# Sample attention rebuilt in rows of (key head, head, token) inside a two-layer decoder step

**Profile.** How to read it: one execution, slowest core, us unless ns; L and a number is a source line. 1 busy time by engine, 2 the same in 40 slices (tenths; PEclk the granted TensorE clock), 3 DMA queues, 4 the chain that set the end, 5 groups by cost and what they waited for, 6 DMA issues and landing times.

```text
span 2792.4 us, 43858 instructions
## 1 busy us (share of the span) xinstructions
PE 2704.7 (97%) x17850; PEld 2673.5 (96%) x17850; DVE 1525.5 (55%) x2298; ACT 750.8 (27%) x1153; POOL 81.5 (3%) x61
## 2 busy tenths in 40 slices
PE   6999999999899999999998999989999999999998
PEld 5999999999899999999998998889899999999998
DVE  3223888310655555666665776622566666555656
ACT  4233222311422222222223336512322222222221
POOL 0000000011000000000004000001100000000000
PEclk8999999999999999999999999979999999999999
DMA  3111112122111111111111110101111111111112
GB/s 116 43 38 51 49 49 55 53 62 61 39 47 40 45 46 46 46 46 46 46 39 44 46 62 18 32 1 38 39 47 46 46 46 41 43 46 46 46 47 73
DMA packets 191975, 130.60 MB, mean 47 GB/s; under 512 B 6052, under 2 KB 178940, under 8 KB 191868
## 3 DMA queue, kind: packets, MB, share of 16 engines
q1 hardware_dynamic: 181032, 123.74, 14.7%
q10 hardware_dynamic: 10868, 5.79, 0.7%
HBM read 123.32 MB, written 8.15 MB: 47 GB/s over the span
## 4 chain that ended last, share of the span: by engine, by line
PE 95%; DVE 2%; ACT 1%; issue 0%; SPq 0%; DMA 0%; POOL 0%; DVEq 0%; ACTq 0%; POOLq 0%
PE ps L332 70%; PE ps L1696 13%; PE ps L323 2%; PE ps L803 1%; PE ps L826 1%; PE ps L873 1%; PE ps L829 1%; PE ps L1727 1%; PE ps L1752 1%; PE ps L813 1%; DVE hl L1450 1%; PE ps L890 0%; DVE x L1549 0%; DMA wraw<-in_sgu_w_in 0%; PE ps L1730 0%
## 5 line engine op out<-in xcount | busy, mean ns | idle before, releaser
L332 PE MATMUL ps<-hh,wh 128*128 128x384 f32 (+1 forms) x2616 | 854.1, 326 | 3.7 <-ACT rbc L1221 2.8
L332 PE MATMUL ps<-hh,wl 128*128 128x384 f32 (+1 forms) x2616 | 853.1, 326 | 0.0
L332 PE MATMUL ps<-hl,wh 128*128 128x384 f32 (+1 forms) x2616 | 852.6, 326 | 0.0
L302 ACT ACTIVATE wh<-wraw 128x1024 fp32r<-128x1024 f32 x200 | 212.5, 1062 | 1157.0 <-PE ps L332 1007.9
L332 PEld LDWEIGHTS ps<-hh,wh 128*128 128x128 f32 x2616 | 491.1, 188 | 4.9 <-ACT rbc L1221 3.8
L332 PEld LDWEIGHTS ps<-hl,wh 128*128 128x128 f32 x2616 | 491.0, 188 | 0.0
L332 PEld LDWEIGHTS ps<-hh,wl 128*128 128x128 f32 x2616 | 491.0, 188 | 0.0
L306 DVE TENSOR_TENSOR wl<-wraw,wh 128x1024 fp32r<-128x1024 f32 x200 | 246.8, 1235 | 323.6 <-ACT wh L302 320.0
L1475 DVE TENSOR_TENSOR a_sb<-ps,rbc 128x768 f32<-128x768 f32 x88 | 84.4, 959 | 465.4 <-PE ps L332 464.8
L332 PE MATMUL ps<-fh,wh 128*128 128x384 f32 (+1 forms) x1008 | 330.2, 328 | 5.3 <-DVE wl L306 5.3
L332 PE MATMUL ps<-fh,wl 128*128 128x384 f32 (+1 forms) x1008 | 330.6, 328 | 0.0
(11 more groups left out here) (227 smaller groups left out, 3167.7 us busy)
## 6 DMA issues: line engine op xcount, KB each, us to landing
wraw<-in_ffn_w_up SPq DMA_DIRECT2D x88, 512.0 KB, 3.9
wraw<-in_ffn_w_down SPq DMA_DIRECT2D x44, 512.0 KB, 3.3
wraw<-in_sgu_w_in SPq DMA_DIRECT2D x32, 512.0 KB, 4.4
wraw<-in_sgu_w_out SPq DMA_DIRECT2D x16, 512.0 KB, 4.2
wraw<-in_attn_w_qkv SPq DMA_DIRECT2D x12, 512.0 KB, 3.6
xin<-in_x_prompt SPq DMA_DIRECT2D x4, 1024.0 KB, 8.1
xm<-in_x_prompt SPq DMA_DIRECT2D x8, 512.0 KB, 3.8
wraw<-in_attn_w_o SPq DMA_DIRECT2D x8, 512.0 KB, 4.0
```

Source lines behind the costliest of these rows:

```text
L302: act.activation(wh[:, s, :], wraw[:, s, :], ACT.Copy).then_inc(w_hi, 1)
L332: ins = pe.matmul(ps[:, BANK[area] + c, 0:cn], w[:, s, col:col + 128], mov[part][:, k, c0:c0 + cn], start=start and i == 0 and n == 0, sto ...
```

**Old kernel.**

| what | value |
|---|---|
| device time, median of 3 | 2793.44 us (2791.8 to 2797.63) |
| the profiled execution | 2794.57 us, span 2792.4 us |
| TensorE busy | 2704.7 us, 97% of the span |
| VectorE, ScalarE, GpSimd busy | 1525.5, 750.8, 81.5 us |
| TensorE's share of the chain that ended last | 95% |
| mean granted TensorE clock | 0.982 |

**Task.**

```python
def sink_attention(q, k, v, q_pos, k_pos, sinks):
    logits = einsum('bnqkgd,bnskd->bnkgqs', q, k) * HEAD_DIM ** -0.5
    rel = q_pos[:, :, None] - k_pos[:, None, :]
    valid = (rel >= 0) & (rel < WINDOW) & (k_pos[:, None, :] >= 0)
    logits = where(valid, logits, -inf)
    m = maximum(max(logits, axis=-1), sink)
    p = exp(logits - m)
    probs = p / (sum(p, axis=-1) + exp(sink - m))
    return einsum('bnkgqs,bnskd->bnqkgd', probs, v)

def swa_sample(h, buf_k, buf_v, ...):            # h: 8 batches x 8 tokens
    q, k, v = swa_project(h, w_qkv, q_norm, k_norm, pos)
    k_all = concatenate([buf_k, k], axis=1)      # 128 cached + 8 new
    v_all = concatenate([buf_v, v], axis=1)
    o = sink_attention(q, k_all, v_all, pos, k_pos, sinks)
    return o.reshape(...) @ w_o, k_all[:, -WINDOW:], v_all[:, -WINDOW:]
```

**Modification.** Rows of the sample attention become (key head, head, token), 4 x 4 x 8 = 128 partitions, with the batch along the row. Six units of transposes (sample queries, new keys, cached keys of two batches at a time) stand in the prompt steps c = 5, 9, ..., 25, in PSUM bank 0; the transposes of the last token tile as a whole are dropped. Scores are 32 matmuls of 32 rows x 136 columns (128 cached keys and 8 new), issued in step 30; the new keys' scores are copied over the old ones in PSUM under a mask. ScalarE takes the exponentials from PSUM with the row sum alongside. The value product is a matmul with all cached values and one with the difference of new and cached values for the first 8 keys; normalising follows it, and 16 matmuls with the identity turn the result. GpSimd's zeroing of padded buffers is gone, and both caches are loaded ahead of the prompt steps. `sample_sinks` (three small VectorE operations) and the buffers are not shown, nor the removed bodies, which stand in the kernel above.

```diff
+        def unit_at(c):
+            return c // 4 - 1 if c % 4 == 1 and 1 <= c // 4 <= UNITS else None
+        def z_place(b):
+            return Z_BANK[b // 3], (128 + NT) * (b % 3)
+        def z_small(col, n=NB):
+            return stt[:, col:col + n]
...
             sp.dma_start(kc[:, :, :], cache_swa_k[0].rearrange("b w h d -> w b (h d)")).then_inc(kc_in, 16)
+            sp.dma_start(vc[:, :, :], cache_swa_v[0].rearrange("b w h d -> w b (h d)")).then_inc(kv_in, 16)
+            for b in range(NB):
+                sp.dma_start(vn[:, b, :], qkv[64 + NT * b:64 + NT * b + NT, 8, 1280:1536]).then_inc(vn_in, 16)
...
-            sp.wait_ge(o_ok, PAIRS_A)
-            sp.dma_start(vc[:, :, :], cache_swa_v[0].rearrange("b w h d -> w b (h d)")).then_inc(kv_in, 16)
...
+            def take_unit(w):
+                act.wait_ge(z_t, w + 1)
+                if w == 0:
+                    for a in range(2):
+                        ins = act.activation(zq[:, a, :, :].rearrange("p b (h t) -> p h b t", t=NT),
+                                             ps[:, 0, 256 * a:256 * a + 256].rearrange("p (h b t) -> p h b t", h=4, t=NT), ACT.Copy)
+                elif w == 1:
+                    ins = act.activation(zk[:, :, :, 128:128 + NT], ps[:, 0, 0:128].rearrange("p (g b t) -> p g b t", g=2, t=NT), ACT.Copy)
+                else:
+                    b = 2 * (w - 2)
+                    ins = act.activation(zk[:, :, b:b + 2, 0:128].rearrange("p g b n -> p b g n"),
+                                         ps[:, 0, :].rearrange("p (b g n) -> p b g n", b=2, g=2), ACT.Copy)
+                ins.then_inc(z_c, 1)
...
-                if piece is not None and piece[0] <= 8:
+                if piece is not None and piece[0] < 8:
                     take_piece(*piece)
...
-            act.wait_ge(o_ok, PAIRS_A + 1)
+                if unit_at(c) is not None:
+                    take_unit(unit_at(c))
+            act.wait_ge(z_nm, 1)
+            act.wait_ge(p_t, GROUPS_A)
+            for b in range(NB):
+                bank, col = z_place(b)
+                ins = act.activation(zp[:, b, :], ps[:, bank, col:col + 128], ACT.Exp, bias=z_small(Z_NM + b, 1), scale=HD ** -0.5,
+                                     accum_out=z_small(Z_DEN + b, 1))
+                if b % 4 == 3:
+                    ins.then_inc(z_exp, 1)
+            act.activation(z_small(Z_SINK), z_small(Z_NM), ACT.Exp, bias=z_small(Z_POS, 1)).then_inc(z_esk, 1)
+            act.wait_ge(z_f, 1)
+            act.activation(hh[:, :, SEQ:T].rearrange("p k (b t) -> p k b t", t=NT),
+                           ps[:, 5, :].rearrange("p (b k t) -> p k b t", k=KT, t=NT), ACT.Copy).then_inc(z_h, 1)
...
                 act.wait_ge(o_t, k + 1)
-                act.activation(hh[:, k, 0:SEQ].rearrange("p (a n) -> p a n", a=2), turned_banks(k), ACT.Copy)
-                act.activation(hh[:, k, SEQ:T], qkv[:, 8, 128 * k:128 * k + 64], ACT.Copy).then_inc(h_hi, 1)
+                act.activation(hh[:, k, 0:SEQ].rearrange("p (a n) -> p a n", a=2), turned_banks(k), ACT.Copy).then_inc(h_hi, 1)
...
+                dve.tensor_tensor(vn[:, :, :], vn[:, :, :], vc[0:NT, :, :], sub).then_inc(z_vd, 1)
+            def sample_max():
+                dve.wait_ge(z_s, 1)
+                for a, bank in enumerate(Z_BANK):
+                    n = min(3, NB - 3 * a)
+                    sc = ps[:, bank, 0:(128 + NT) * n].rearrange("p (b n) -> p b n", b=n)
+                    dve.copy_predicated(sc[:, :, 0:NT], tb2[:, C_NEW:C_NEW + NT].bitcast(i32).unsqueeze(1).to_broadcast([128, n, NT]),
+                                        sc[:, :, 128:128 + NT]).then_inc(z_mrg, 1)
+                for a, bank in enumerate(Z_BANK):
+                    n = min(3, NB - 3 * a)
+                    sc = ps[:, bank, 0:(128 + NT) * n].rearrange("p (b n) -> p b n", b=n)
+                    dve.wait_ge(z_mrg, a + 1)
+                    dve.reduce_max(z_small(Z_MAX + 3 * a, n), sc[:, :, 0:128], AX.X).then_inc(z_max, 1)
+                dve.wait_ge(z_max, 3)
+                dve.wait_ge(z_sink, 3)
+                dve.tensor_scalar(z_small(Z_NM), z_small(Z_MAX), -HD ** -0.5, z_small(Z_NEG, 1), mult, ALU.min).then_inc(z_nm, 1)
+            def sample_rest():
+                for a in range(2):
+                    half = slice(4 * a, 4 * a + 4)
+                    dve.wait_ge(z_pt, a + 1)
+                    dve.tensor_copy(zpT[:, half, :].rearrange("p b n -> p (b n)"), ps[:, 5 + a, :]).then_inc(z_pc, 1)
+                    dve.wait_ge(z_pc, a + 1)
+                    dve.tensor_tensor(zpn[:, half, :], zpT[0:NT, half, :],
+                                      tb2[0:NT, C_NEWT:C_NEWT + 128].unsqueeze(1).to_broadcast([NT, 4, 128]), mult).then_inc(z_pn, 1)
+                dve.wait_ge(z_esk, 1)
+                dve.tensor_tensor(z_small(Z_DEN), z_small(Z_DEN), z_small(Z_SINK), add).then_inc(z_dn, 1)
+                dve.wait_ge(z_dn, 1)
+                dve.reciprocal(z_small(Z_DEN), z_small(Z_DEN)).then_inc(z_dn, 1)
+                dve.wait_ge(z_dn, 2)
+                dve.wait_ge(z_pv, 1)
+                dve.tensor_tensor(zo[:, :, :], ps[:, 7, :].rearrange("p (b d) -> p b d", d=HD),
+                                  z_small(Z_DEN).unsqueeze(2).to_broadcast([128, NB, HD]), mult).then_inc(z_o, 1)
+                dve.wait_ge(z_h, 1)
+                dve.tensor_tensor(hl[:, :, SEQ:T].rearrange("p k (b t) -> p k b t", t=NT),
+                                  ps[:, 5, :].rearrange("p (b k t) -> p k b t", k=KT, t=NT),
+                                  hh[:, :, SEQ:T].bitcast(f32).rearrange("p k (b t) -> p k b t", t=NT), sub)
             dve.wait_ge(nsk_ok, 1)
...
+                if c == 8:
+                    sample_sinks()
+                if c == 16:
+                    sample_values()
+            sample_max()
             take_o(PAIRS_A - 1)
...
+            sample_rest()
...
                     pe.wait_ge(qk_c, 3 * n + j)
+                if n >= 3 and j == 0:
+                    pe.wait_ge(z_c, n - 2)
...
+                if c == GROUPS_A - 2:
+                    sample_scores()
...
-                if piece is not None and piece[0] <= 8:
+                if piece is not None and piece[0] < 8:
                     transposes(*piece)
+                if unit_at(c) is not None:
+                    sample_unit(unit_at(c))
+            def sample_unit(w):
+                pe.wait_ge(qk_c, 3 * (w + 3))
+                if w == 0:
+                    for g in range(NKV):
+                        for h in range(4):
+                            r, col = 64 * (g % 2), 256 * (g // 2) + 64 * h
+                            ins = pe.matmul(ps[r:r + 64, 0, col:col + 64], qkv[64:128, 8, 256 * g + HD * h:256 * g + HD * h + HD],
+                                            idn[64:128, 64:128], start=True, stop=True)
+                elif w == 1:
+                    for g in range(2):
+                        ins = pe.transpose(ps[:, 0, 64 * g:64 * g + 64], qkv[64:128, 8, 1024 + 128 * g:1024 + 128 * g + 128],
+                                           idn[64:128, 64:128])
+                else:
+                    pe.wait_ge(kc_in, 16)
+                    for b in range(2):
+                        for g in range(2):
+                            ins = pe.transpose(ps[:, 0, 256 * b + 128 * g:256 * b + 128 * g + 128],
+                                               kc[:, 2 * (w - 2) + b, 128 * g:128 * g + 128], idn[:, :])
+                ins.then_inc(z_t, 1)
+            def sample_scores():
+                pe.wait_ge(z_c, UNITS)
+                for b in range(NB):
+                    bank, col = z_place(b)
+                    for g in range(NKV):
+                        r = 64 * (g % 2)
+                        ins = pe.matmul(ps[32 * g:32 * g + 32, bank, col:col + 128 + NT], zq[r:r + 64, g // 2, b, :],
+                                        zk[r:r + 64, g // 2, b, :], start=True, stop=True, skip_group_check=True)
+                ins.then_inc(z_s, 1)
...
+            for a in range(2):
+                pe.wait_ge(z_exp, a + 1)
+                for b in range(4):
+                    ins = pe.transpose(ps[:, 5 + a, 128 * b:128 * b + 128], zp[:, 4 * a + b, :], idn[:, :])
+                ins.then_inc(z_pt, 1)
+            pe.wait_ge(z_vd, 1)
             for b in range(NB):
-                if b >= 4:
-                    pe.wait_ge(kc_c, b - 3)
-                keys_twice(pe, 3 + b % 4, kc[:, b, :]).then_inc(kc_t, 1)
+                if b % 4 == 0:
+                    pe.wait_ge(z_pn, b // 4 + 1)
+                for g in range(NKV):
+                    o = ps[32 * g:32 * g + 32, 7, HD * b:HD * b + HD]
+                    pe.matmul(o, zpT[:, b, 32 * g:32 * g + 32], vc[:, b, HD * g:HD * g + HD], start=True, stop=False, skip_group_check=True)
+                    ins = pe.matmul(o, zpn[:, b, 32 * g:32 * g + 32], vn[:, b, HD * g:HD * g + HD], start=False, stop=True,
```

(129 more changed lines are left out.)

**After the run.** Change in run time: -1.2%.

The kernel after takes 2757.72 us (median of four, 2756.13 to 2764.14) against 2792.62 us for the kernel before on the same chip (2791.42 to 2797.63): a ratio of 0.9876, 95% interval 0.9856 to 0.9896, or 35 us less. The profiled execution has a span of 2754.1 us and took 2756.13 us; TensorE is busy for 2672.0 us where it was 2704.7 us.

What follows compares the result with a forecast made beforehand. TensorE was taken to bound the prompt steps. Of 64.5 us removed, 22 for the new tail and 7.5 for added work left 35 us, plus one or two: 2793.4 becomes 2756 us, range 2748 to 2764.

Steps and rivals of the forecast that it cites:

- What bounds it: In the prompt steps TensorE is busy 90.00 of 90.00 us, so work added there is paid in full.
- What is added to the prompt steps, 7.5 us net: Prompt steps: transposes 2.0 us, 64-column matmuls 1.7, merged scores 4.6, less removed last-tile pieces; about 7.5 us net with gaps.
- gaps at the switches: Prompt steps: lost time where TensorE switches to the added work, counted within the 7.5 us net.
- The new tail, 22 us: Behind the last prompt output: maxima, exponentials, transposes, value products (13.7 us at half clock), normalising and folding; sum 22 us.
- The half clock: Value products: TensorE, nearly idle before them, runs at half clock, so they take 13.7 us, not 6.9.
- The first part of the tail and the turning back: Tail: maxima 1.5 us, exponentials 1.5, first half's transposes, copy and mask 1.6; after the products, normalising and folding 4.
- Behind the tail, one or two us: After the tail: small sample copies leave the chain, gaining one or two us more.
- The strongest way to the other side: Prompt steps: units and bank 0 waits break lockstep, half clock over 120 us, about 2840 us; slower given 0.03.

**Why the prediction was right, and where its terms were wrong.**

The main cause of the gain is the score work that went. Before, 128 matmuls with block-padded queries took 27.5 us in the open, and turning the cached keys and the new keys' scores ahead of them another 8.4. After, 32 matmuls of 32 rows by 136 columns take 1.99 us inside the prompt steps. Put back into the kernel after, 112 matmuls of the padded form cost 24.59 us in the trace, 70% of the gain, and 22 to 26 us in the measured times; left out of the kernel before, they alone gave 17.2 us in the trace and 21 us in the median. The difference between 24.6 and 17.2 is VectorE's work on 64 partitions: the first half of the softmax and the new keys' part of the scores ran under the matmuls and come into the open when they go (the half takes 8.0 us there). The softmax on 128 partitions takes 4.6 us from the last prompt output to the first value product and has no such hidden half; that this is what lets the rest of the matmuls' time be gained is read from these rows, as no run changed the softmax alone.

The prediction was 2756 us in a range of 2748 to 2764, and 2757.72 came. Its direction and its mechanism hold; two terms were wrong by several microseconds in opposite directions.

- *What bounds it.* TensorE sets the pace of the prompt steps, so what is added there is paid in full: right. It is busy for 108 of 108 us after, and 24.59 us of matmuls put there made the kernel 22 to 26 us longer.
- *What is added to the prompt steps, 7.5 us net.* Too high: 3.8 us. The merged scores were put at 0.145 us each, with two row halves in alternation as in the prompt's scores. They took 0.062 each (1.99 us for 32). Their weights are only 32 columns wide and go round four column quarters as well, where 112 matmuls that all used the same rows and columns of the engine took 0.220 each; that the quarters run side by side is read from this comparison, and no run changed them alone. The other transposes came as estimated (0.44 us for four, 1.47 for the sixteen). With all of it moved out, the prompt steps were 5.5 us shorter, and the dropped transposes of the last token tile had freed 1.7, so next to nothing is left for gaps at the switches, which had been put at about one. The Trainium skill says in "TensorEngine Tiling (Array Packing)", section "Key Properties", that different tiles load and multiply in parallel; the 0.062 us agree.
- *The new tail, 22 us.* Too low: 29.9 us, from 1805.7 to 1835.56. The step that failed is the value products, 64 matmuls of 64 columns for 13.7 us at the half clock. They took 22.4, 0.35 us each, because one with 128 rows of weights and one with 8 rows stand in turn, and at every change between the two TensorE loses time: 0.17 us of idle stand ahead of each weight load. The prediction had no term for these changes. With 128 rows in both products, the stretch was 3.1 us and the kernel took 2738.3 us; with the products grouped by kind, so that one change was left, the products took 4.1 us in all and the kernel 2742.31 us. So the products had been priced by the wrong thing: without the changes they cost not 13.7 but 3 to 4 us, as here too products in four column quarters overlap in the trace. The changes cost 18 to 19 us. The Trainium skill says in the same section of "TensorEngine Tiling (Array Packing)" that changing the tiling mode, and not just the tile, drains TensorE; the trace agrees, 0.17 us of idle ahead of each weight load.
- *The half clock.* Foreseen, and seen: 0.50 over the value products. By itself it was not what made them long, for at the same 0.50 the grouped ones took 4.1 us.
- *The first part of the tail and the turning back.* Maxima, exponentials, transposes and mask: 4.6 us expected, 4.6 measured, but by luck, for the path was another. Expected were 1.5 us to the end of the maxima, 1.5 for four exponentials and 1.6 for the transposes, copy and mask of the first half, with the second half hidden. Measured are 0.6 us to the first exponential, 2.9 to the second half's transposes and 1.1 for these (rows at 1806.26, 1809.22 and 1810.34), since the kernel issues the transposes of both halves ahead of the products; the first half's copy and mask hide. Normalising and turning: 4 us expected, 2.7 measured (1832.85 to 1835.56).
- *Behind the tail, one or two us.* 3.4 us. About 2.2 of them are the clock, which rose earlier: the first set of eight transposes took 1.50 us and not 1.98, the second 0.87 and not 1.27, the first nine matmuls of the projection 1.74 and not 3.09. The rest goes with the waits for the copies, which the sample's small copies have left: they are 2.4 us long and not 2.6 to 2.7, and the chain has two of them and not four.
- *Not foreseen.* In the profiled execution after, the clock rose 2.65 us of work earlier at the start of the prompt steps, ahead of all that the change touches. The same code can do without it: the kernel with grouped value products, whose first steps are the same, had a late rise in its profiled execution (2745.7 us, the longest of its four). Whether the change makes an early rise more frequent stays open.

In the sum, 3.7 us too many in the prompt steps stand against 8 too few in the tail, and the rest, 3.4 and 2.65 us, closed the gap. That the time came out within 2 us of the forecast is in good part the luck of that balance.

The strongest way to the other side, that the units break the lockstep of the prompt steps and TensorE falls to half clock there, did not happen: 1.00 from 1689 to 1797. Where the units stand matters all the same. With units and merged scores moved behind the prompt steps the kernel took 2771.96 us, 14 more: four key transposes needed 1.1 us and not 0.44, the scores 3.65 and not 1.99, and TensorE waited for ScalarE's copies in between. So a third to two fifths of the gain (11 us by the ratios to the kernel before, 14 by the medians) hang on the place, and the rest is there without it.

**What to carry to other kernels.**

Before pricing small matmuls one by one, look at what stands next to them: neighbours with the same number of weight rows in different row halves or column quarters overlap (0.062 us for 136 columns of float32), and neighbours that change between 128 and 8 rows lose time at each change (0.35 us for 64 columns at half clock, against 0.06 to 0.07 at the same clock when grouped by kind). Bring both kinds to the same number of rows, or group them by kind in a way that keeps the sums; a kernel that does either and still computes everything was not tried here. And when work is taken off the critical engine in a tail, ask what had been hidden under it: 24 us of matmuls were worth 17 while VectorE's softmax stood behind them, and 24.6 (put back, in the trace) once it had been widened to all partitions.

**What the runs showed of the hardware that was not expected.**

- The changes between 128-row and 8-row weights: 22.4 us of products with 63 changes against 4.1 us when grouped, at the same granted clock of 0.50.
- The granted clock stayed at 0.50 through 22.6 us in which TensorE is recorded as busy for 22.54 us, in the kernel after and in both others with that order of products (22.42 of 22.60 us with the units moved, 22.44 of 22.50 with the score work put back). A recorded busy share near 1 does not mean that the clock will rise. With 128 rows in both products it rose within them (0.65 over 1811.4 to 1814.5, 1.00 over the next 3 us). The rate of 0.50 is the lower of the two levels, 1.2 of 2.4 GHz. What differs in the rows is the share of the weight loads (11.49 of 22.60 us against 2.86 of 3.10); that the idle at each change of rows keeps the clock down is argued, not shown, for the grouped products at 0.50 were over too soon to tell.
- The time at which the clock rises at the start of the prompt steps differs between executions of the same code by microseconds: from the first prompt scores to those of step 6 it is 22.0 us in the kernel before, 19.5 in the kernel after, and 24.8 in the profiled execution with grouped value products, which has the same code as the kernel after up to there. The kernel before with its padding left out, which has the same code as the kernel before up to there, has 24.9 against 22.0. Of the four profiled executions with the transposes and scores of the sample in the prompt steps three have 19.5, of the three without them none (22.0, 22.0, 24.9); that is too few to say whether the change has a part in it.
